# First and third weights of experts 4 to 6 in whole 2 MB transfers behind whole up products, in place of quarters

## The chip, the core and the metric

The kernel runs on one core of a Trainium2 chip. The metric is the device time of one execution in microseconds. TensorE multiplies, VectorE and ScalarE empty its results, GpSimd gathers rows, and SyncE issues the transfers that bring the weights from HBM. Below, 1 MB is a million bytes and the KB of the rows are 1024 bytes, so a "2048 KB" weight is 2.10 MB.

## What is computed

One decoder layer: an RWKV-7 branch and a block-sparse attention branch, merged by gates, and then a mixture of 32 experts in four groups. The change touches the mixture alone. For every token the router takes two experts, and

```python
xs = ht[tok]
hid = jax.nn.silu(lax.ragged_dot(xs, w1, sizes)) * lax.ragged_dot(xs, w3, sizes)
ys = lax.ragged_dot(hid, w2, sizes) * weights.reshape(-1)[order][:, None].astype(h.dtype)
out = jax.ops.segment_sum(ys, tok, num_segments=T)
```

There are 512 tokens of width 1024. Each of the 32 experts has a first and a third weight of 1024x512 and a second one of 512x1024, in float32: three times 2.10 MB, all of which are read whatever the router picks.

## The kernel before

The two branches and the merge take about the first 565 us, and the experts the rest. The experts are taken in order, each on 64 rows of gathered tokens. The rows of two experts (a pair) are gathered by GpSimd's indirect transfer (`gather`) and turned by TensorE (L2184). For expert e, TensorE does the "up" products of the rows with the first weight (L2198) and the third weight (L2199), `first_products(e)`, 8 steps of two matmuls each, which count `up_mm` up by one after every second step, so four times in an expert. ScalarE and VectorE make `hid` of them, TensorE turns that (L2204), and the "down" product with the second weight, `second_product(e)` (L2212), follows behind the next expert's up products. Between them stand the products that put a pair's results back to their tokens (L2236, L2237). A last group of them (L2323) ends the kernel, with the additions of L1645 and the stores of L543.

Each of the three weights has three buffers, used in turn (c = e mod 3, `NSLOT` = 3): `W1_IN`, `W3_IN` and `W2_IN`. So the first and third weights of expert e can be loaded only when expert e - 3 has done its up products with that buffer, and the second weight when the down product of e - 3 is done.

All of these loads are issued by SyncE in one hand-written order: for each e from 3 on, `load_w13(e)` and then `load_w2(e - 1)`. The queue is served in order. `load_w13` knows two forms:

- whole: one wait for all four counts of expert e - 3, and then both weights with one transfer each (L493, L494), counted by `w1_in` and `w3_in`;
- in parts (`load_w13_parts`, for the experts in `IN_PARTS`): each quarter of the two weights waits only for the quarter of expert e - 3's up products that reads the same rows of the buffer, and has a transfer of its own of 512 KB (L485 for the first weight, L486 for the third). TensorE in turn waits for each quarter apart, by the semaphores `w13_in`, which an earlier part of the kernel has used and left at `W13_BASE`.

A row of a partition is 4096 elements, 16 KB, in a whole transfer, and 1024 elements, 4 KB, in a quarter. Before, `IN_PARTS` holds experts 3 to 6 and 28 to 31. Of expert 3 only the third weight is loaded in this way, since its first weight has been brought early (L504). `whole_before`, `parts_count`, `w1_count` and `w3_count` (L313 to L316) work out from `IN_PARTS` what each semaphore must have reached.

Of the kernel before, what the change touches and what calls it, by code (L numbers as in the profile page):

```python
# [29 lines left out]
NEXP, GROUPS, EPG = 32, 4, 8  # L30
# [56 lines left out]
def hybrid_layer(nc, A, out):  # L87
# [5 lines left out]
    with ctx:  # L93
# [108 lines left out]
        NSLOT = 3  # L202
# [106 lines left out]
        solve_mm, solve_v, solve_a = ([sem(f"{n}{k}") for k in range(NG)] for n in ("solve_mm", "solve_v", "solve_a"))  # L309
        w13_in = (solve_mm, solve_v, solve_a)  # L310
        w2_part = ((w1_in[0], w1_in[2]), (w1_in[1], w3_in[0], w3_in[1], w3_in[2]))
        IN_PARTS = (*range(NSLOT, NSLOT + 4), *range(NEXP - 4, NEXP))
        whole_before = lambda e: sum(i % NSLOT == e % NSLOT and i not in IN_PARTS for i in range(min(e, NEXP)))  # L313
        parts_count = lambda e: sum(16 if i == NSLOT else 32 for i in IN_PARTS if i <= e and i % NSLOT == e % NSLOT)
        w1_count = lambda e: 16 * whole_before(e) + (16 if e % NSLOT == 2 else 0)
# [101 lines left out]
        def _(sp):  # L417
# [61 lines left out]
            def load_w13_parts(e):  # L479
                c = e % NSLOT  # L480
                for q in range(4):
                    part = slice(1024 * q, 1024 * q + 1024)
                    sp.wait_ge(up_mm, 4 * (e - NSLOT) + q + 1)
                    if e > NSLOT:
                        sp.dma_start(W1_IN[c][:, part], w1_src[e][:, part]).then_inc(w13_in[c][q], 16)  # L485
                    sp.dma_start(W3_IN[c][:, part], w3_src[e][:, part]).then_inc(w13_in[c][q], 16)  # L486

            def load_w13(e):
                c = e % NSLOT
                if e in IN_PARTS:  # L490
                    return load_w13_parts(e)
# [1156 lines left out]
        def _(pe):  # L1648
# [591 lines left out]
            def first_products(e):  # L2240
                c = e % NSLOT
                pe.wait_ge(xt_a, 2 * (e // 2) + (2 if e else 1))
                if e == 0:
                    pe.wait_ge(s_first_w1, 32)
                elif e not in IN_PARTS or e == NSLOT:
                    pe.wait_ge(w1_in[c], w1_count(e) + (16 if e > NSLOT or c else 0))
                if e not in IN_PARTS:
                    pe.wait_ge(w3_in[c], w3_count(e) + 16)
                if e:
                    pe.wait_ge(hid_v, e)  # L2250
                for q in range(4):
                    if e in IN_PARTS:
                        pe.wait_ge(w13_in[c][q], W13_BASE[c] + parts_count(e))
# [107 lines left out]
```

## Time and profile before

| | us |
|---|---|
| median of 3 runs | 1064.57 |
| lowest and highest | 1063.34, 1066.16 |
| the profiled execution, its own time | 1065.68 |
| its span in the profile | 1063.9 |
| TensorE busy | 1018.8 (96%) |
| VectorE busy | 532.6 (50%) |
| ScalarE busy | 314.5 (30%) |
| GpSimd busy | 140.4 (13%) |
| read from HBM | 272.00 MB |

The 1.8 us between the profiled execution's time and its span lie outside the span. The page of the profile cuts the span in 40 slices of 26.6 us and gives for each the busy share of every engine, the clock that TensorE was granted, the mean busy share of the 16 DMA engines and the GB/s that they moved. Busy shares say how full a unit is, not whether anything waits for it. That is told by the chain of waits (what released each step of the chain that ended last) and by the waits of an engine (who it waited for, how long and how often). The SPq rows of the timeline are the moments at which SyncE issued a transfer.

### The profile page before, as it was taken

The numbers are of one execution on the slowest core, as the hardware profiler recorded it, in microseconds if no ns is written. First come the engines' busy times: TensorE is split into PE (matmuls) and PEld (weight loads), VectorE is DVE, ScalarE is ACT, GpSimd is POOL, SyncE is SP. The second block draws the span as 40 slices with busy tenths as digits, with TensorE's granted clock in tenths as the row PEclk, the third lists the DMA queues.
The fourth block names the chain that finished last, engine by engine and source line by source line (L and its number), as shares of the span: only waits on it lengthen the run. The fifth ranks groups of instructions, "written<-read, shape, count | busy, mean of one in ns | idle before, by whom it ended". The sixth has DMA issues, their size and how long they took to land.

```text
span 1063.9 us, 19572 instructions
## 1 busy us (share of the span) xinstructions
PE 1018.8 (96%) x8614; PEld 664.3 (62%) x8614; DVE 532.6 (50%) x785; ACT 314.5 (30%) x546; POOL 140.4 (13%) x160
## 2 busy tenths in 40 slices
PE   8999999998898899999998999999999999999998
PEld 6777899998895678878787434444344334444343
DVE  4668842356546756575665524433343334333344
ACT  4467742043336761321333111111111111111110
POOL 0000000465944800000002100000000000000000
PEclk9999999999999999999999999999999999999999
DMA  9632021000004056467498799999999999999994
GB/s 387 229 116 115 1 80 43 12 5 5 4 4 159 8 178 244 152 218 237 170 383 341 263 388 422 426 427 427 426 426 427 427 425 425 428 429 417 416 415 169
DMA packets 42982, 273.29 MB, mean 257 GB/s; under 512 B 8032, under 2 KB 8176, under 8 KB 28688
## 3 DMA queue, kind: packets, MB, share of 16 engines
q1 hardware_dynamic: 39488, 264.42, 61.7%
q0 software_dynamic: 2400, 4.28, 1.2%
q10 hardware_dynamic: 1008, 3.31, 0.8%
q8 instruction: 69, 1.13, 0.4%
q14 instruction: 17, 0.14, 0.0%
HBM read 272.00 MB, written 4.19 MB: 260 GB/s over the span
## 4 chain that ended last, share of the span: by engine, by line
PE 80%; DMA 9%; DVE 4%; ACT 4%; issue 2%; SPq 0%; ACTq 0%; DVEq 0%; POOLq 0%
PE banks L1704 28%; PE banks L2198 18%; PE banks L2212 9%; DMA w_tok<-in_w 4%; DMA w_qkv<-in_w 3%; PE banks L2236 2%; DMA ring<-in_w_mix 2%; PE banks L1862 2%; PE banks L2237 2%; PE banks L2204 2%; PE banks L1864 2%; PE banks L1877 1%; PE banks L2184 1%; ACT xT L911 1%; PE banks L1841 1%
## 5 line engine op out<-in xcount | busy, mean ns | idle before, releaser
L1583 DVE TENSOR_TENSOR hid<-banks,silu_a 64x512 f32<-64x512 f32 x32 | 22.2, 693 | 197.8 <-ACT silu_a L916 197.8
L2212 PE MATMUL banks<-w_ring,hidT 128*64 128x512 f32 x512 | 116.8, 598 | 1.1 <-ACT hidT L920 1.1
L1570 DVE SCALAR_TENSOR_TENSOR mod<-banks,row_weight,mod 64x512 f32<-64x512 f32 x64 | 47.9, 748 | 70.3 <-PE banks L2212 69.3
L2198 PE MATMUL banks<-w_tok,xT 128*64 128x512 f32 x176 | 78.3, 596 | 1.8 <-DMA w_ring<-in_w 1.8
L916 ACT ACTIVATE silu_a<-banks 64x512 f32<-64x512 f32 x32 | 18.9, 592 | 205.9 <-PE banks L2199 205.9
L2199 PE MATMUL banks<-w_tok,xT 128*64 128x512 f32 x176 | 79.6, 606 | 0.0
L2199 PE MATMUL banks<-w_ring,xT 128*64 128x512 f32 x176 | 78.3, 596 | 0.0
L1577 DVE TENSOR_TENSOR x<-x,banks 128x1024 f32<-128x1024 f32 x60 | 71.8, 1220 | 12.6 <-PE banks L2237 12.2
L2212 PEld LDWEIGHTS banks<-w_ring,hidT 128*64 128x64 f32 x512 | 34.3, 136 | 67.1 <-issue 65.8
L2198 PE MATMUL banks<-w_ab,xT 128*64 128x512 f32 x160 | 72.4, 607 | 3.5 <-DMA w_tok<-in_w 3.4
L1704 PE MATMUL banks<-x_r,ring_r 128*128 128x512 f32 x192 | 74.9, 390 | 0.6 <-DVE tokm_r L1085 0.6
L2198 PE MATMUL banks<-w_ring,xT 128*64 128x512 f32 x160 | 70.7, 595 | 0.3 <-DMA w_qkv<-in_w 0.3
L2199 PE MATMUL banks<-w_qkv,xT 128*64 128x512 f32 x160 | 70.8, 595 | 0.0
L1704 PE MATMUL banks<-ring_r,hT_r 128*128 128x256 f32 (+1 forms) x224 | 68.5, 329 | 2.0 <-DVE zr_r L1085 2.0
L1007 POOL DMA_INDIRECT picked<-h_table,pair_slots x16 | 16.0, 998 | 352.5 <-PE banks L2184 346.1
L920 ACT ACTIVATE hidT<-banks 128x256 f32<-128x256 f32 x32 | 12.3, 384 | 168.1 <-PE banks L2204 168.1
L1704 PE MATMUL banks<-x_r,tokm_r 128*128 128x512 f32 x152 | 59.7, 393 | 0.0
L2236 PE MATMUL banks<-pairs_r 128*128 128x512 f32 x120 | 51.1, 426 | 5.2 <-ACT xT L911 4.6
L1372 DVE SCALAR_TENSOR_TENSOR mod<-ada_buf,small,mod 128x512 f32<-128x512 f32 x64 | 48.0, 750 | 11.8 <-DMA ada_buf<-in_w_ada 6.9
L758 ACT ACTIVATE ring<-banks 128x512 f32<-128x512 f32 (+1 forms) x64 | 33.0, 517 | 63.8 <-PE banks L1877 30.5
L2198 PEld LDWEIGHTS banks<-w_tok,xT 128*64 128x64 f32 x176 | 23.0, 137 | 45.8 <-issue 45.1
L2198 PEld LDWEIGHTS banks<-w_ab,xT 128*64 128x64 f32 x160 | 21.5, 139 | 44.2 <-issue 43.6
(395 smaller groups left out, 2327.2 us busy)
## 6 DMA issues: line engine op xcount, KB each, us to landing
w_ring<-in_w SPq DMA_DIRECT2D x42, 2048.0 KB, 25.4
w_tok<-in_w SPq DMA_DIRECT2D x16, 2048.0 KB, 25.9
ada_buf<-in_w_ada SPq DMA_DIRECT2D x64, 256.0 KB, 3.4
w_ab<-in_w SPq DMA_DIRECT2D x8, 2048.0 KB, 25.7
w_qkv<-in_w SPq DMA_DIRECT2D x7, 2048.0 KB
w_tok<-in_w SPq DMA_DIRECT2D x24, 512.0 KB, 17.0
w_ring<-in_w SPq DMA_DIRECT2D x24, 512.0 KB, 17.3
w_ring<-in_w SPq DMA_DIRECT2D x10, 1024.0 KB, 13.2
```

The source lines that it names most:

```text
L758: act.activation(dst.rearrange("p h n -> p (h n)"), src, ACT.Copy).then_inc(solve_a[k], 1)
L1372: dve.scalar_tensor_tensor(mod[:, n, :], ada_buf[:, q % NADA, :], small[:, 8 + k:9 + k], mod[:, n, :], ALU.mult, ALU.add).then_inc(ada_use ...
L1570: dve.scalar_tensor_tensor(dst[:, 512 * n:512 * n + 512], bank[5][SLOTS * n:SLOTS * n + SLOTS, :], weight_of(e), gate2[:, n, :], ALU.mult, ...
L1577: dve.tensor_tensor(xx, xx, product_banks(q)[:, :, :], ALU.add).then_inc(prod_v, 1)
L1583: dve.tensor_tensor(hid[:, :], bank[3][SLOTS:P, :], silu_a[:, :], ALU.mult).then_inc(hid_v, 1)
L1704: mm = pe.matmul(dst, a[i][:, k, col_a], b[l][:, k, col_b], start=(k == 0 and n == 0), stop=(k == nk - 1 and n == 2))
L1862: mm = pe.matmul(b_[rows, at], tt_, inv, start=True, stop=True)
L1864: mm = pe.matmul(a_[rows, at], invt, pp, start=True, stop=True)
L2198: pe.matmul(bank[2][0:SLOTS, :], rows, w1_of(k), start=(k == 0), stop=(k == KT - 1))
L2199: mm = pe.matmul(bank[3][SLOTS:P, :], rows, w3[:, k, :], start=(k == 0), stop=(k == KT - 1))
L2212: mm = pe.matmul(bank[5][SLOTS * n:SLOTS * n + SLOTS, :], hidT[:, k, :], w2[:, k, 512 * n:512 * n + 512], start=(k == 0), stop=(k == 3))
L2236: pe.matmul(product_banks(q)[:, n, :], onto, rows_hi[:, 512 * n:512 * n + 512], start=True, stop=False)
```

## The change

`IN_PARTS` loses experts 4, 5 and 6. Expert 3's third weight and all of experts 28 to 31 stay in quarters.

```diff
-        IN_PARTS = (*range(NSLOT, NSLOT + 4), *range(NEXP - 4, NEXP))
+        IN_PARTS = (NSLOT, *range(NEXP - 4, NEXP))
         whole_before = lambda e: sum(i % NSLOT == e % NSLOT and i not in IN_PARTS for i in range(min(e, NEXP)))
         parts_count = lambda e: sum(16 if i == NSLOT else 32 for i in IN_PARTS if i <= e and i % NSLOT == e % NSLOT)
         w1_count = lambda e: 16 * whole_before(e) + (16 if e % NSLOT == 2 else 0)
```

The order in which SyncE issues the transfers, at expert 4 (`w_tok` is its first weight's buffer, `w_ring` its third's, and the last row the second weight of expert 3; a minus is before, a plus is now):

```order
 L486 DMA w_tok<-in_w3 128x1024 [waits up_mm] x4
-L485 DMA w_tok<-in_w1 128x1024 [waits up_mm]
-L486 DMA w_ring<-in_w3 128x1024
-L485 DMA w_tok<-in_w1 128x1024 [waits up_mm]
-L486 DMA w_ring<-in_w3 128x1024
-L485 DMA w_tok<-in_w1 128x1024 [waits up_mm]
-L486 DMA w_ring<-in_w3 128x1024
-L485 DMA w_tok<-in_w1 128x1024 [waits up_mm]
-L486 DMA w_ring<-in_w3 128x1024
+L493 DMA w_tok<-in_w1 128x4096 [waits up_mm]
+L494 DMA w_ring<-in_w3 128x4096
 L499 DMA w_ring<-in_w2 128x4096 [waits w2_mm]
```

Four waits for one more count of `up_mm` each, with two quarter transfers behind every one, have become one wait for the fourth count with two whole transfers behind it. The same happens at experts 5 and 6, so that 24 transfers become 6. Nothing moves past another transfer.

TensorE's order in expert 4's up products, at the third and fourth quarter before and the first one now:

```order
-L2198 MATMUL banks<-w_tok,xT 64x512 [waits solve_v2]
-L2199 MATMUL banks<-w_ring,xT 64x512
-L2198 MATMUL banks<-w_tok,xT 64x512
-L2199 MATMUL banks<-w_ring,xT 64x512
-L2198 MATMUL banks<-w_tok,xT 64x512 [waits solve_v3]
+L2198 MATMUL banks<-w_tok,xT 64x512 [waits w3_in1,hid_v,w1_in1,xt_a]
+L2199 MATMUL banks<-w_ring,xT 64x512
```

The matmuls are the same. Each quarter waited for its own part of the weights (`solve_v0` to `solve_v3`), and now the first matmul waits for both whole weights.

## Rows read from the trace of the kernel before

**Rows 1.** The page's slices: TensorE, DMA busy share and GB/s.

```profile
PE   8999999998898899999998999999999999999998
...
DMA  9632021000004056467498799999999999999994
GB/s 387 229 116 115 1 80 43 12 5 5 4 4 159 8 178 244 152 218 237 170 383 341 263 388 422 426 427 427 426 426 427 427 425 425 428 429 417 416 415 169
```

**Rows 2.** TensorE's waits for the experts' weights, 580 to 1064 us: total, times, longest.

```profile
PE banks L2198 <- DMA w_tok<-in_w: 3.4, 2, 1.9
PE banks L2198 <- DMA w_ring<-in_w: 1.8, 1, 1.8
...
PE banks L2198 <- DMA w_qkv<-in_w: 0.3, 1, 0.3
```

**Rows 3.** The chain of waits, 830 to 1064 us: start, length, what.

```profile
835.12 1.11 PE banks L2184 x8
...
863.11 1.11 PE banks L2184 x8
...
938.03 37.50 DMA w_tok<-in_w
```

**Rows 4.** TensorE's timeline, first wait and expert 27: start, length, [idle, releaser].

```profile
885.68 0.86 PE L2198 MATMUL banks<-w_ab,xT 128*64 128x512 f32 x1 [1.59 <-DMA w_tok<-in_w]
...
973.23 0.69 PE L2204 MATMUL banks<-consts,hid 64*128 64x64 f32 x4
975.77 0.61 PE L2198 MATMUL banks<-w_ab,xT 128*64 128x512 f32 x1 [1.85 <-DMA w_tok<-in_w]
```

**Rows 5.** SyncE's issues for experts 4 and 5, timeline, 600 to 645 us.

```profile
610.72 0.33 SPq L485 DMA_DIRECT2D w_tok<-in_w  x1
611.09 0.43 SPq L486 DMA_DIRECT2D w_ring<-in_w  x1
...
615.87 0.33 SPq L485 DMA_DIRECT2D w_tok<-in_w  x1
616.24 0.43 SPq L486 DMA_DIRECT2D w_ring<-in_w  x1
620.54 0.33 SPq L499 DMA_DIRECT2D w_ring<-in_w  x1
...
628.18 0.33 SPq L485 DMA_DIRECT2D w_ring<-in_w  x1
```

**Rows 6.** Stretches: us, busy (x) of each engine, PEclk, DMA share, GB/s.

```profile
611.00:611.50 0.50, 0.50 (x6) 0.21 (x4) 0.00 (x0) 0.00 (x0) 0.00 (x0) 1.00 0.00 0
611.50:612.00 0.50, 0.50 (x6) 0.15 (x4) 0.00 (x0) 0.00 (x0) 0.00 (x0) 1.00 0.78 172
612.00:616.00 4.00, 4.00 (x20) 1.25 (x17) 0.00 (x0) 0.13 (x1) 0.00 (x0) 1.00 0.93 324
616.00:620.00 4.00, 4.00 (x24) 1.78 (x23) 2.89 (x4) 1.55 (x3) 0.99 (x1) 1.00 0.97 354
620.00:656.00 36.00, 35.76 (x170) 14.30 (x168) 11.46 (x15) 5.16 (x10) 0.99 (x1) 1.00 1.02 414
```

**Rows 7.** Longer stretches from the queue's restart, and the stretch of whole transfers.

```profile
611.25:656.00 44.75, 44.51 (x212) 17.61 (x210) 14.36 (x19) 6.84 (x13) 1.98 (x2) 1.00 1.00 396
611.25:676.00 64.75, 64.18 (x304) 25.64 (x302) 23.88 (x30) 10.43 (x20) 2.98 (x3) 1.00 1.01 406
...
700.00:850.00 150.00, 148.34 (x689) 60.04 (x686) 56.08 (x67) 21.42 (x42) 4.96 (x5) 1.00 1.01 427
```

**Rows 8.** An earlier restart with whole transfers: its first issue, and the stretch after it.

```profile
546.46 0.33 SPq L506 DMA_DIRECT2D w_tok<-in_w  x1
...
546.75:556.00 9.25, 9.25 (x42) 7.67 (x41) 3.98 (x8) 2.02 (x7) 0.34 (x1) 1.00 0.92 361
```

**Rows 9.** Stretches around the first wait for weights and around the last two.

```profile
885.00:890.00 5.00, 4.32 (x13) 1.64 (x15) 1.40 (x3) 0.66 (x2) 0.00 (x0) 0.66 1.04 441
...
940.00:978.00 38.00, 33.91 (x160) 14.56 (x158) 15.15 (x19) 5.72 (x11) 0.99 (x1) 1.00 1.00 425
```

## The prediction

> **What bounds the kernel now.** I read the page's slices first [rows 1]. TensorE is at nine tenths almost everywhere, which looks as if TensorE were the bound. The line under it says otherwise for the experts: from the 25th slice on the DMA engines are at nine tenths too, at 415 to 429 GB/s to the end, where in most of the first 560 us they are half idle. Two full units: the question is which of them waits for the other at the end.
>
> TensorE's waits answer it [rows 2]. Among its waits from 580 us on, four are for experts' weights: 3.4 us (two), 1.8 and 0.3, together 5.5 us. The first ends at 885.68 us after 1.59 us, for expert 21's weights [rows 4]. The chain of waits has its last DMA step at 938.03 us: 37.5 us from the issue to the landing of expert 27's third weight [rows 3]. TensorE stood idle for 1.85 us before that expert's first matmul, at 975.77 us [rows 4]. From there the chain holds TensorE's steps and short handovers up to the last products, and no transfer. So the end is set thus: the queue of transfers, served in order, must have brought everything up to expert 27; then comes a fixed run of TensorE of some 88 us.
>
> The pace confirms it. A pair of experts takes TensorE 28.0 us where it doesn't wait (863.11 - 835.12, rows turned to rows turned [rows 3]). The two experts' six weights are 12.58 MB, at 427 GB/s [rows 7] 29.5 us, with the gathered rows still to come. DMA is slower by at least 1.5 us a pair, TensorE's early lead is used up at 884 us, and **every microsecond that the queue loses between 611 and 975 us lands on the end**, as long as the queue doesn't run dry anywhere else.
>
> **What the change does to the queue.** The order of transfers stays, and so does TensorE's, as the two pieces of the order show. What moves is when the first and third weights of experts 4, 5 and 6 are handed in, and in what pieces. At expert 4 that matters, because just then the queue is empty: 0 GB/s from 611.0 to 611.5 us [rows 6]. The first quarters, issued at 610.72 us, end this hole [rows 5].
>
> *Term 1, the late start: +5.15 us.* Now the first transfer waits for expert 1's whole up products. The release of the fourth quarter was the same event, and its issue stands at 615.87 us. 615.87 - 610.72 = 5.15 us [rows 5].
>
> *Term 2, what a restart with whole transfers loses.* The trace shows one: two whole transfers onto a queue that had just run out, first issue at 546.46 us [rows 8]. From 546.75 to 556 us it moved 361 GB/s x 9.25 us = 3.34 MB, worth 7.82 us at 427 GB/s. So of the 9.54 us since the issue 1.72 us were lost. I take **+1.7 us**, since size, issuing queue and empty queue are those of the changed place. Bounds: at best only the time to the first packet, 0.8 us (611.5 - 610.72, rows 5 and 6); at worst the loss of the quarters' own restart to 620 us. That moved 0.5 x 172 + 4 x 324 + 4 x 354, which is 2.80 MB, worth 6.6 of 9.28 us: 2.7 us [rows 6].
>
> *Term 3, what the quarters lost and the whole ones will not.* From 610.72 to 656 us, when experts 4 to 6 are about in, 45.28 us passed. The queue moved 396 GB/s x 44.75 us = 17.72 MB [rows 7], worth 41.50 us at the 427 GB/s of whole transfers. The quarters thus lost **3.78 us**, their own restart and a lower rate together. (The rate alone: 414 against 427 GB/s over the 36 us from 620 to 656 is 1.1 us.) All of that is given back: -3.8 us.
>
> **Sum:** 5.15 + 1.72 - 3.78 = **+3.1 us**. A check over a longer stretch: to 676 us the queue moved 406 x 64.75 = 26.3 MB, worth 61.6 us. Begun at 615.87 + 1.72 us, that ends at 679.1 us, again 3.1 us late. With the bounds of term 2, +2.2 to +4.1 us.
>
> **What costs nothing.** The eighteen issues saved, 0.33 to 0.43 us each [rows 5], lie on SyncE, which mostly waits. TensorE's matmuls are the same, and its nine waits fewer, between matmuls already supplied, are free where the weights have landed. Expert 4's weights would land about 10 us after 617.6 us, near 628 us, and its up products begin a pair's pace (experts 2 and 3), 28 us, or more behind the event of 615.87 us, so after 643 us. That is cover of some 15 us; without it TensorE would stand at once and not only at the end. No second hole: 4.19 MB keep the queue busy until about 627.4 us, expert 3's second weight is handed in at 620.54 us and carries it to 632.3 us, and the next pair of whole transfers comes by the event of 628.18 us [rows 5]. What is queued behind SyncE's new wait is just that second weight, and its own condition comes later, at 620.54 us. The gathers are GpSimd's and have a queue of their own; they share the engines with 16 KB rows as they do from 660 us on.
>
> **A rule against the trace.** The rows show the rate of 4 KB rows as 414 GB/s and of 16 KB rows as 427 [rows 6, 7], 3% apart, with several transfers queued. The Trainium skill (DMA: Bandwidth & Descriptors, the section Bandwidth) asks for transfers of at least 1 MiB for three quarters of the peak, and counts a fixed cost of about 2 us for one; it speaks for this change. Were the 2 us paid one after another, 18 transfers fewer would be an estimated 36 us, by that page alone. The trace doesn't agree, since pieces that are queued together overlap theirs.
>
> **The end.** The profiled execution lasted 1065.68 us (span 1063.9); with +3.1 us it gives 1068.8. The median of the runs is 1064.57, 1.1 below, and I set the forecast on it: **1067.7 us**. About 0.3% (3.2 us) is what a measurement of this kernel can tell from no change, so the forecast stands a hair inside "no change", by 0.1 us.
>
> **The rivals.**
>
> - *A. The loss is carried to the end*, as above: 1067.7 us, between 1066.8 and 1068.7. For it: rows 2 to 4. Chance 0.79.
> - *B. The late start is hidden.* TensorE's work ahead of it swallows the hole, and the end is TensorE's own: 1064.6 us. For it speaks that no wait for weights stands before 884 us; against it, that the last one, 1.85 us at 975.77, leaves nothing to swallow it. Chance 0.08.
> - *C. Slower, by TensorE's clock.* At the first wait the granted clock fell: 0.66 on the mean of 885 to 890 us, so 5 x 0.34 = 1.7 us of work were lost; around the last two waits it stayed at 1.00, though the last, of 1.85 us, is the longer one [rows 4, 9]. The lower level is half, 1.2 of 2.4 GHz. With the queue 3.1 us later the waits begin before 884 us, and a fall that comes before the wait for expert 27 is paid out of that wait. Behind it nothing pays: +3.1 + 1.7 = +4.8 us, 1069.4 us. The point from which it decides is the last wait, then at about 979 us. Nothing in the rows puts a fall there. Chance 0.09.
> - *D. Faster: the pieces are the greater evil.* If the hole were covered and the queue alone gained the 1.1 us of term 3, it would be 1063.5 us. Against it: what hides the hole hides the rate too. Even with term 2 at nothing the sum is 5.15 - 3.78 = +1.4 us. Chance 0.04, disturbances of the measurement in it.
> - That the change doesn't do what it says is excluded by the order of the issues.
>
> **How the numbers follow.** The time is A's. The range must hold 8 in 10: A's own bounds, 1066.8 to 1068.7, widened by what three runs of one kernel differ among themselves (1063.34 to 1066.16, so about 1.2 us either way), give 1065.4 to 1069.8; C lies in it, B and D are left out. Slower by over 0.3% means above 1067.8: a little under half of A (0.37), and C: 0.46. Faster is D: 0.04. The rest, 0.50, is within 0.3%.
>
> **What would show it.** The issue of L493 for expert 4 at about 615.9 us and the queue empty from 611 to about 616.7; the landing of experts 7 and later 3 us later than before; TensorE's first wait for weights one or two pairs earlier than 884 us (3.1 us at 1.5 us or more a pair), so near 856 or 828 us; their sum up from 5.5 to about 8.5 us; the first matmul of expert 27 at about 978.9 us, and the rest as long as before. It is wrong if expert 27 begins at 975.8 us (B), if the clock falls after 979 us (C), or if the queue starts at its full rate at once, which would put the sum near +2.

## The result, and the profile after

| | before | changed |
|---|---|---|
| median of 20 runs, us | 1064.61 | 1067.20 |
| lowest and highest | 1060.52, 1066.95 | 1065.28, 1070.27 |
| ratio, 95% interval | | 1.0029 (1.0020 to 1.0039) |
| the profiled execution, its span | 1065.68, 1063.9 | 1067.44, 1065.5 |

The change costs 2.6 us, forecast 3.1. The interval leaves out 1, so the loss is real, though it is small beside the spread of single runs.

SyncE's issues, from the timeline of the changed kernel, 600 to 632 us. They answer to [rows 5].

```profile
600.05 5.48 SPq L486 DMA_DIRECT2D w_tok<-in_w  x4
614.40 0.33 SPq L493 DMA_DIRECT2D w_tok<-in_w  x1
614.77 0.43 SPq L494 DMA_DIRECT2D w_ring<-in_w  x1
619.07 0.33 SPq L499 DMA_DIRECT2D w_ring<-in_w  x1
626.71 0.33 SPq L493 DMA_DIRECT2D w_ring<-in_w  x1
```

Expert 4's weights are handed in at 614.40 us in place of 610.72 to 616.24. In this execution everything up to here ran 1.47 us earlier than in the one of before (614.40 against the 615.87 of the same event). The difference comes from ahead of this place (the issue at 601.52 us before stands at 600.05 now, also 1.47 earlier), and it hides a part of the loss when spans are compared (+1.6 us). So in all that follows I use a **gauge** that leaves it out: from the moment at which expert 1's whole up products are done, seen in SyncE's issue, to the first matmul of expert 27. Before it is 975.77 - 615.87 = 359.90 us.

Stretches of the changed kernel, the hole and what follows it; columns as in [rows 6].

```profile
609.50:615.00 5.50, 5.50 (x30) 2.11 (x27) 0.00 (x0) 0.59 (x1) 0.00 (x0) 1.00 0.00 0
614.50:623.94 9.44, 9.44 (x50) 3.87 (x51) 4.38 (x6) 1.96 (x4) 0.99 (x1) 1.00 0.91 344
614.50:656.00 41.50, 41.26 (x196) 16.61 (x197) 15.81 (x20) 6.74 (x13) 1.98 (x2) 1.00 0.99 411
656.00:700.00 44.00, 43.34 (x204) 17.81 (x202) 17.49 (x22) 7.39 (x14) 1.98 (x2) 1.00 1.00 426
```

Read the last column. The 16 DMA engines moved nothing for 5.5 us, where before the hole was half a microsecond to one [rows 6]. TensorE was busy through all of it (5.50 of 5.50): a hole in the queue shows in no busy line of TensorE, and nothing waits for it yet. Behind it the queue is full again.

TensorE's waits for experts' weights in the changed kernel, 580 to 1066 us, against [rows 2]; then its timeline at the first of them (expert 19) and at expert 27, against [rows 4].

```profile
PE banks L2198 <- DMA w_ring<-in_w: 4.5, 2, 2.6
...
PE banks L2198 <- DMA w_qkv<-in_w: 1.1, 1, 1.1
...
PE banks L2198 <- DMA w_tok<-in_w: 0.3, 1, 0.3
```

```profile
857.26 1.08 PE L2198 MATMUL banks<-w_tok,xT 128*64 128x512 f32 x1 [2.64 <-DMA w_ring<-in_w]
...
976.50 0.69 PE L2204 MATMUL banks<-consts,hid 64*128 64x64 f32 x4
977.44 0.61 PE L2198 MATMUL banks<-w_ab,xT 128*64 128x512 f32 x1 [0.26 <-DMA w_tok<-in_w]
```

The first wait for weights has moved from 884 to 854.6 us, one pair of experts earlier, 240 us behind its cause. Expert 27 begins at 977.44, so the gauge is 977.44 - 614.40 = **363.04 us, +3.14**. The sum of the waits did not grow with it: 5.9 us against 5.5. Two stretches of the granted clock tell why:

```profile
855.00:865.00 10.00, 7.74 (x23) 2.54 (x25) 1.94 (x3) 1.19 (x3) 0.00 (x0) 0.66 1.00 428
946.00:954.00 8.00, 6.59 (x24) 2.60 (x26) 1.86 (x3) 1.11 (x2) 0.00 (x0) 0.79 1.01 430
```

TensorE's clock fell to 1.2 GHz twice, behind the waits of experts 19 and 25. That took 10 x 0.34 = 3.4 us and 8 x 0.21 = 1.7 us of its work, before only 1.7 in one fall [rows 9]. While the queue sets the pace, such a fall is paid out of the next wait, which shrinks: the one of expert 27 from 1.85 to 0.26 us, 1.6 less. The sum of waits is therefore no measure of what the queue lost; the start of the last one that waits is.

### The profile page after: what moved, and what is told of

Its sections match the earlier page's. It is cut to its first block, busy times and chain, and to the rows that moved or that the text cites. A ratio compares the mean times of both kernels' runs of the same rounds, so it can differ in the third digit from the quotient of the medians.

```text
span 1065.5 us, 19557 instructions
## 1 busy us (share of the span) xinstructions
PE 1021.0 (96%) x8614; PEld 663.3 (62%) x8614; DVE 531.5 (50%) x785; ACT 314.4 (30%) x546; POOL 141.2 (13%) x160
## 4 chain that ended last, share of the span: by engine, by line
PE 77%; DMA 12%; DVE 4%; ACT 3%; issue 2%; SPq 0%; ACTq 0%; DVEq 0%; POOLq 0%
PE banks L1704 29%; PE banks L2198 17%; PE banks L2212 8%; DMA w_tok<-in_w 4%; DMA w_ring<-in_w 3%; DMA w_qkv<-in_w 3%; PE banks L2236 2%; DMA ring<-in_w_mix 2%; PE banks L1862 2%; PE banks L1864 1%; PE banks L1877 1%; PE banks L2184 1%; PE banks L2204 1%; PE banks L2237 1%; ACT xT L911 1%
## 5 line engine op out<-in xcount | busy, mean ns | idle before, releaser
L2198 PE MATMUL banks<-w_tok,xT 128*64 128x512 f32 x176 | 82.9, 625 | 4.5 <-DMA w_ring<-in_w 4.5
L2199 PE MATMUL banks<-w_ring,xT 128*64 128x512 f32 x176 | 83.0, 625 | 0.0
L2199 PE MATMUL banks<-w_tok,xT 128*64 128x512 f32 x176 | 77.9, 595 | 0.0
L2198 PE MATMUL banks<-w_ring,xT 128*64 128x512 f32 x160 | 70.8, 595 | 1.1 <-DMA w_qkv<-in_w 1.1
L1704 PE MATMUL banks<-ring_r,x_r 128*128 128x256 f32 x256 | 47.7, 288 | 0.2 <-DVE ring_r L1085 0.2
```

The lines of the kernel that those rows point to most:

```text
L1704: mm = pe.matmul(dst, a[i][:, k, col_a], b[l][:, k, col_b], start=(k == 0 and n == 0), stop=(k == nk - 1 and n == 2))
L2198: pe.matmul(bank[2][0:SLOTS, :], rows, w1_of(k), start=(k == 0), stop=(k == KT - 1))
L2199: mm = pe.matmul(bank[3][SLOTS:P, :], rows, w3[:, k, :], start=(k == 0), stop=(k == KT - 1))
```

## The experiments

Each run's gauge is from its own profile; the whole times are ratios to the kernel before on the same chip. The fourth column is a second measure, which looks at the queue alone: the MB that the DMA engines moved in the 155 us from 5 us ahead of the gauge's event, and in brackets what the difference to before is worth at 427 GB/s, plus for time lost. Two theories were set against each other. **H**: the queue stands empty longer at expert 4, and that time lands on the end. **P**: whole transfers cost by their form, each expert its share.

| run | gauge, us | against before | moved, MB (us) | whole time, ratio (95%) |
|---|---|---|---|---|
| before | 359.90 | | 64.66 | |
| changed kernel | 363.04 | +3.14 | 63.30 (+3.2) | 1.0029 (1.0020 to 1.0039) |
| the same again (e10) | 363.32 | +3.42 | 63.32 (+3.1) | 1.0035 (1.0018 to 1.0052) |
| e1, only 4 whole | 364.21 | +4.31 | 62.91 (+4.1) | 1.0047 (1.0027 to 1.0068) |
| e2, only 5 and 6 whole | 359.23 | -0.67 | 64.66 (0.0) | 0.9999 (0.9983 to 1.0015) |
| e3, quarters, handed in late | 364.00 | +4.10 | 62.89 (+4.1) | 1.0037 (1.0020 to 1.0053) |
| e4, halves | 360.20 | +0.30 | 64.66 (0.0) | 0.9989 (0.9974 to 1.0004) |
| e5, 1.05 MB less at expert 10 | 358.15 | -1.75 | 64.66 (0.0) | 0.9969 (0.9949 to 0.9989) |
| e6, 1.05 MB less at expert 28 | 359.74 | -0.16 | 64.76 (-0.2) | 0.9996 (0.9976 to 1.0016) |
| e7, handed in later still | 368.84 | +8.94 | 60.61 (+9.5) | 1.0087 (1.0055 to 1.0120) |
| e8, 5 and 6 in halves | 359.17 | -0.73 | 64.98 (-0.7) | 0.9992 (0.9976 to 1.0008) |
| e9, e8 with two eighths first | 358.88 | -1.02 | 65.13 (-1.1) | 0.9992 (0.9976 to 1.0009) |

Up to expert 27, e6 has the transfers of before, and its gauge is 0.16 us off; e10 is 0.28 off the changed kernel's. So the gauge repeated to 0.3 us in two pairs, where single whole times of one kernel spread over 5 us or more. It can be off by more than that: at expert 27's first matmul the DMA engines had moved 153.92 MB in e2, 154.16 before and 154.31 in e4, counted from 5 us ahead of the event, although its weights stand behind the same bytes in the queue. These 0.39 MB are worth 0.9 us. I trust a difference under half a microsecond only where both measures have it. (e5's saving comes later than the 155 us, so only its gauge can show it.)

**e1, only expert 4 whole.**

```diff
-        IN_PARTS = (NSLOT, *range(NEXP - 4, NEXP))
+        IN_PARTS = (NSLOT, NSLOT + 2, NSLOT + 3, *range(NEXP - 4, NEXP))
```

> Only expert 4 goes over to whole transfers; experts 5 and 6 stay in quarters. The gauge of all these runs is the stretch from the release of expert 4's last weights (the end of expert 1's up products, seen as SyncE's issue, 615.87 us before) to expert 27's first matmul (975.77): 359.9 us before, 363.0 with the whole change. Theory H (the queue stands empty longer at expert 4, and that time lands on the end): the late start 5.15 and the restart 1.7 stay whole, of the 3.78 given back the rate of two experts (two thirds of 1.1) is missing: +3.8 us, gauge 363.7. Theory P (the form itself costs, each expert in whole transfers its share, since TensorE waits for whole weights and the pieces no longer overlap): a third of 3.1, +1.0 us, gauge 360.9.

+4.31: one expert of the three carries the whole loss and more, which is H and excludes P. It is 0.5 above H's own number; by the bytes moved it is +4.1, 0.3 above.

**e2, only experts 5 and 6 whole.**

```diff
-        IN_PARTS = (NSLOT, *range(NEXP - 4, NEXP))
+        IN_PARTS = (NSLOT, NSLOT + 1, *range(NEXP - 4, NEXP))
```

> Expert 4 stays in quarters, experts 5 and 6 go over to whole transfers. Theory H: no longer hole at expert 4, and two experts at the better rate: -0.7 us, gauge 359.2. One doubt: expert 5's weights are now handed in at 628.2 us, where the queue has only about 1 us of work left; if it runs dry, up to 1.7 us of a restart are added, gauge up to 361. Theory P: two thirds of 3.1, +2.1 us, gauge 362.0.

-0.67 in the gauge is H's number, but by luck: by the bytes moved e2 gained nothing, and the doubt in the expectation came true in part. At expert 5 the queue nearly ran dry:

```profile
626.89:630.89 4.00, 4.00 (x21) 1.37 (x18) 0.94 (x2) 0.59 (x1) 0.00 (x0) 1.00 0.86 279
```

The same stretch from the gauge's event on moved 406 GB/s before (627.87 to 631.87 us). The difference, 0.51 MB, is 1.2 us, and the larger transfers win about as much back. The whole time doesn't tell e2 from before. The same form that costs at expert 4 costs nothing on balance at 5 and 6, which is enough against P.

**e3, quarters behind the whole up products.** Of the kernel before, with the hand-in of the change:

```diff
-                    sp.wait_ge(up_mm, 4 * (e - NSLOT) + q + 1)
+                    sp.wait_ge(up_mm, 4 * (e - NSLOT) + (4 if NSLOT < e < NSLOT + 4 else q + 1))
```

> Experts 4 to 6 keep their quarter transfers of 512 KB, but all eight of an expert wait for the whole up products of the expert three before. So the change's late hand-in alone, without its size. Theory H: the late start of 5.15 us without the better rate and with the quarters' own restart, which may lose up to 1 us less since all eight are handed in at once: +4.1 to +5.2 us, gauge 364.0 to 365.1. Theory P: no change, gauge 359.9.

+4.10, at the low end of H. Nothing but the time of the hand-in was changed, and the loss is there. Two stretches of e3, the hole and the 41 us behind it:

```profile
607.00:614.00 7.00, 7.00 (x37) 2.69 (x34) 0.09 (x1) 0.59 (x1) 0.00 (x0) 1.00 0.06 23
613.50:654.53 41.03, 40.79 (x194) 16.35 (x194) 15.47 (x20) 6.63 (x13) 1.98 (x2) 1.00 1.00 400
```

From the first issue at 613.29 to 654.53 us it moved 400 x 41.03 = 16.4 MB, worth 38.4 us at 427 GB/s: 2.8 us lost of 41.2. The changed kernel lost 1.7 over as long a stretch (below). So the larger transfers give back 1.1 us by the bytes, 1.0 by the gauges (364.00 - 363.04).

**e4, halves.**

```diff
+                if e in HALVES:
+                    for h in range(2):
+                        part = slice(2048 * h, 2048 * h + 2048)
+                        sp.wait_ge(up_mm, 4 * (e - NSLOT) + 2 * h + 2)
+                        sp.dma_start(W1_IN[c][:, part], w1_src[e][:, part]).then_inc(w13_in[c][2 * h], 16)
+                        sp.dma_start(W3_IN[c][:, part], w3_src[e][:, part]).then_inc(w13_in[c][2 * h + 1], 16)
+                    return
```

> Experts 4 to 6 in halves of 1 MB, each behind half of the up products. Theory H: the first is handed in at 612.43 us in place of 610.72, so +1.7 us of a late start; two thirds of the rate's gain, -0.7: +1.0 us, gauge 360.9. Theory P: something between quarters and whole transfers, about +1.5 us, gauge 361.4. It tells little between the two; it shows whether the loss goes with the hand-in time.

+0.30, under both numbers. The first half is handed in 1.7 us later than the first quarter was, and almost nothing of it is left at the end, by the bytes moved nothing. H had allowed 0.7 us for the larger pieces; the other 1.0 is the size of what e3 shows the hand-in by pairs to lose, of which halves have fewer, but the two aren't measured apart. The transfers in halves need TensorE to wait by halves too; that part of the edit is left out above.

**e5 and e6, 1.05 MB less in the queue**, at expert 10 or at expert 28 (the number in the condition):

```diff
-                sp.dma_start(W2_IN[c], w2_src[e]).then_inc(w2_in[c], 16)
+                cut = 2048 if e == 10 else 4096
+                sp.dma_start(W2_IN[c][:, 0:cut], w2_src[e][:, 0:cut]).then_inc(w2_in[c], 16)
```

> The kernel before, but only half of expert 10's second weight is loaded (1.05 MB less, the other half of that product uses what lay in the buffer). If the queue sets when expert 27 begins (theory A), 1.05 MB at 427 GB/s are 2.46 us: gauge 357.4 in place of 359.9 and the time 2.5 us less. If TensorE sets the end and hides the queue (rival B), nothing changes.

> The same saving of 1.05 MB, but in expert 28's second weight, which lands behind expert 27's weights. Theory A: TensorE waits for no weight behind 975.77 us, so gauge and time stay as before (0.0 us). If the queue set the end itself, 2.5 us less.

e5 shows that bytes saved in a transfer issued 258 us before expert 27 begins (714.25 and 972.67 us) come off the end, in gauge and in time; rival B would have none of it. Of the 2.46 us only 1.75 came. The bytes moved from 5 us ahead of the event to expert 27's first matmul, before and in e5, tell where the other 0.7 went:

```profile
DMA packets 14824, 154.16 MB, mean 422 GB/s; under 512 B 2466, under 2 KB 2466, under 8 KB 6396
DMA packets 14859, 153.44 MB, mean 423 GB/s; under 512 B 2468, under 2 KB 2468, under 8 KB 6415
```

e5 moved 0.72 MB less and not 1.05. The missing 0.33 MB, 0.8 us at 427 GB/s, can only be of transfers behind expert 27's weights, moved ahead of the last of these; why more of them in this run isn't shown. So the queue did save the whole 2.46 us, and 0.7 of it lies in the gauge's own uncertainty. e6 changes nothing that can be measured: behind expert 27 TensorE sets the end, although the DMA engines are still full there (424 GB/s from 850 to 1000 us in this run).

**e7, expert 4 handed in later still**, on top of the change:

```diff
-                sp.wait_ge(up_mm, 4 * (e - NSLOT + 1))
+                sp.wait_ge(up_mm, 4 * (e - NSLOT + 1) + (1 if e == NSLOT + 1 else 0))
```

> The changed kernel, with expert 4's weights held back by one more count of up_mm, the first quarter of expert 2's up products (about 622.9 us in the clock of before, 7.0 us later). Theory A says that the queue's empty time lands one to one on the end: 3.1 + 7.0 = +10.1 us against before, gauge 370.0. If a part of a late start were hidden, less; if the loss of the change came from anything but the queue's empty time, about +3.1 as with the change.

+8.94, of 10.1 expected. The first issue came at 622.77 us, 7.15 us behind the event of the gauge. Its stretches, the longer hole and the place of expert 27:

```profile
984.00:990.00 6.00, 5.54 (x18) 2.13 (x20) 0.96 (x2) 0.23 (x1) 0.00 (x0) 0.72 0.99 402
612.00:623.00 11.00, 11.00 (x57) 4.34 (x55) 4.38 (x6) 2.06 (x4) 0.99 (x1) 1.00 0.11 27
```

The hole isn't quite empty: 27 GB/s over 11 us are 0.3 MB, the gathered rows of a pair, which otherwise take 0.7 us of a full queue. That is most of what is missing, and by the bytes moved, +9.5 us, nothing else is missing. The first row belongs to rival C, below.

**e8 and e9, the pieces of a version that could beat both.** e8 keeps expert 4 in quarters and takes e4's halves for 5 and 6. e9 also splits expert 4's first quarter, so that its first eighth waits for only one of expert 1's eight steps, counted on a semaphore that is free by then (the parts of the edit on TensorE's waits and counts are left out):

```diff
+                for h in range(2 if e == NSLOT + 1 else 0):
+                    part = slice(512 * h, 512 * h + 512)
+                    sp.wait_ge(*((up_mm, 5) if h else (logit_mm, 2)))
+                    sp.dma_start(W1_IN[c][:, part], w1_src[e][:, part]).then_inc(w13_in[c][0], 16)
+                    sp.dma_start(W3_IN[c][:, part], w3_src[e][:, part]).then_inc(w13_in[c][0], 16)
```

> Expert 4 in quarters as before, experts 5 and 6 in halves of 1 MB. Theory H: the early hand-in at expert 4 is kept, and the better rate of longer rows at two experts gives at most 0.7 us; the runs with experts 5 and 6 whole (gauge -0.7) and all three in halves (+0.3) bracket it: gauge 359.2 to 359.9, the time the same as before within its interval. Theory P, which a gain or loss for each expert not in quarters would need: gauge 361 or more.

> As e8, and the first quarter of expert 4's first and third weights goes in two eighths, the first of them handed in behind the first step of expert 1's up products, 0.86 us earlier than before. Theory H: the queue's empty time gets 0.86 us shorter, rows of 2 KB take back a little: gauge 358.4 to 359.2 and the time about 1 us under before, which the runs can hardly tell from none. If the hand-in time at expert 4 doesn't matter, gauge as e8.

By the gauge both are better than before, by 0.7 and 1.0 us, and the bytes moved agree (0.7 and 1.1); e9's step from e8, 0.3 to 0.4 us, is no larger than the gauge's spread. By the whole times neither can be told from before: 0.9992, with 1 inside the interval. I don't claim a faster version.

**e10, the changed kernel again.**

> The changed kernel once more, for how well the gauge repeats: 363.0 us in its first profile, so 362.7 to 363.4 by theory H. The stretch behind expert 27's first matmul to the end of the span: 88.1 us, or 89.8 if TensorE's clock falls behind that matmul.

+3.42, at the upper edge of what H had, and 88.09 us behind expert 27 (1069.01 - 980.92).

## Why the prediction was right

**What bounds the kernel.** Right, but for a slip in the reading of the slices: the DMA engines are full up to the last slice but one, and the last has 169 GB/s, behind the last weights. The chain after has the same shape: its last DMA step is expert 27's third weight, issued at 939.70 us.

```profile
939.70 37.50 DMA w_tok<-in_w
977.20 0.25 issue
977.44 0.61 PE banks L2198
```

The "fixed run of TensorE" behind it is fixed indeed: from expert 27's first matmul to the last addition (1060.70 before, 1062.37 after) it is 84.93 us in both. That a microsecond of the queue lands on the end is shown from two sides, by e5 and e7. The queue was forecast to be slower by at least 1.5 us a pair; where TensorE waits for it, a pair takes 30.0 us against 28.0, so it is 2.0.

**Term 1**, the late start, +5.15: right as a hand-in time. Its mere effect, measured alone in e3, is +4.1, in both measures. The quarters of before were handed in by pairs, one pair every 1.7 us, and lost about 1 us more in this than eight quarters handed in at once. My sum had that microsecond inside term 3, so it came out the same.

**Term 2**, the restart, +1.72: from 614.40 to 656 us the queue moved 411 x 41.5 = 17.1 MB, worth 39.9 of 41.6 us, so 1.7 us lost. In e10 it is 1.7 again (410 x 41.6 = 17.06 MB, worth 39.9 of 41.6 us). The neighbouring restart that I took it from was the right row to take. Over the first 9.54 us alone, as there, it is 1.9 (344 x 9.44 = 3.25 MB, worth 7.6).

**Term 3**, given back, -3.78: right as a sum, and the runs divide it. About 1.0 is the hand-in by pairs (5.15 - 4.10), 1.0 to 1.1 the size of the pieces, and the 1.7 that is left is what restarts with 2 MB transfers cost; the quarters' restart by itself wasn't measured. I had read the 1.1 from the rates, and named the wrong thing there: the 414 GB/s of 620 to 656 us aren't the rate of 4 KB rows.

```profile
DMA packets 3277, 14.91 MB, mean 414 GB/s; under 512 B 466, under 2 KB 466, under 8 KB 3001
```

Of that stretch's packets 276 are of 16 KB, 4.5 of the 14.9 MB, since the second weights went whole there too. So 414 is a mixture, and rows of 4 KB alone should be somewhat slower. The 3.78 us don't depend on it, being bytes over a whole stretch, and the 1.1 is borne out by e3.

**The sum** of +3.1 is +3.14 and +3.42 in the gauges and +2.6 in the medians of 20 runs, whose interval (0.20 to 0.39%, 2.1 to 4.2 us) holds all three. The bytes moved say +3.2 and +3.1. What I gave an even chance, on which side of 0.3% it falls, stays even: 1.0029.

**The rule.** The runs put the gain of 18 transfers fewer and rows four times as long at 1.0 us (e3 against the change). The Trainium skill (DMA: Bandwidth & Descriptors, Bandwidth) would prefer the large transfers, and they are better, by that 1.0 us. Its fixed 2 us each, which stand in the section Latency and other measured facts, are not seen where transfers queue up behind each other: 18 fewer brought 1.0 us and not 36. Its other advice, in Rules for kernel authors, to issue a DMA early, is the one that decided here.

**The rivals.** B is excluded by e3, e5 and e7, and D by the measured ratio, whose interval lies above 1. C did not occur in the changed kernel's two profiles, but e7 shows it: expert 27 begins at 984.46 us, the mean clock of 984 to 990 us is 0.72, and from that matmul to the last addition pass 86.65 us (1071.11 - 984.46) in place of 84.93. So a fall behind the last wait costs 1.7 us, as priced, and one before it nothing. Of twelve profiles of this study one had it. How often it comes in unprofiled runs isn't known.

**What I had said the profile would show**: the issue, the hole, experts' weights later, the first wait a pair earlier and TensorE's fixed rest all came. The sum of waits, forecast to rise to about 8.5 us, stood at 5.9. That step was wrong, since I had not counted the falls of the clock against the waits that pay for them.

Open: why e1, with the larger transfers at expert 4, is no better than e3 (+4.1 us in both by the bytes moved, where a third of the gain of 1.0 us was due); and how the quarters' loss of 3.78 us divides between their restart and the hand-in by pairs. Both are at the limit of what the measures tell.

## What to carry to other kernels

Where a queue and an engine are both full, look for the last place at which the engine waits for the queue. Every stretch in which the queue stood empty ahead of it, however long ago and however well hidden then, is on the path, and every stretch behind it is not. How early the first piece goes into an empty queue is worth more than how large the pieces are: cut finely where the queue is about to run dry, and coarsely where it is full. In this kernel the late first piece cost 4.1 us (e3), and larger pieces gave 1.0. The cut can be coarse only where work is left in the queue: whole transfers at expert 5, with about 1 us left by my estimate, cost 1.2 us of the queue (e2), while behind the change's late hand-in, with more left, the queue stayed full there (430 GB/s from 626.4 to 630.4 us). And measure between two events of one execution where whole times spread more than the effect.

## What I had not expected of the hardware

- The length of a wait doesn't tell whether TensorE's granted clock falls behind it. It fell behind waits of 1.59 us (before), 2.64 and 1.87 us (the changed kernel). It stayed at 1.00 from 855 to 975 us in e7, behind waits of 2.17, 2.33, 2.17 and 1.85 us, and from 850 to 1000 us in e6, behind waits of 1.36, 1.93, 1.83 and 1.86 us. Between the profiles of one kernel the falls lie at other places, while the first matmuls of the waiting experts stay 30.0 us a pair apart (before: 915.71, 945.73, 975.77 us).
- A queue that restarts with 2 MB transfers loses about 1.7 us whether 4 MB or 6 MB are handed in at once: in e7, 404 GB/s x 34.5 us from 622.5 to 657 us are 13.9 MB, worth 32.6 of the 34.2 us since the issue, so 1.6.
